# Router logits as f32 products with the transposed tokens stationary, tile by tile

### What does this kernel compute?

```python
def _moe_swiglu(h, router_w, router_b, w_gate, w_up, w_down):
    t = h.reshape(B * S, D)
    logits = (t @ router_w).astype(jnp.float32) + router_b.astype(jnp.float32)
    top_logits, top_idx = lax.top_k(logits, TOP_K)
    gates = jax.nn.softmax(top_logits, axis=-1)
    combine = jnp.einsum('tk,tke->te', gates, jax.nn.one_hot(top_idx, N_EXPERTS))
    y = jnp.zeros_like(t)
    for e in range(N_EXPERTS):
        y = y + combine[:, e:e + 1] * _swiglu(t, w_gate[e], w_up[e], w_down[e])
```

### Which lines change?

The tokens are no longer split and the router weights no longer padded and split. The PSUM transposes are copied to RT as f32, three by ScalarE and the last by VectorE. For each tile, right after its own transposes, eight products with a 128 x 128 block of RT stationary and the 8 router columns moving give the logits with tokens on the partitions, so the copy and the transposes back are gone.

```diff
--- before.py
+++ after.py
@@ -133,11 +133,8 @@
         IOT = at("IOT", [P, P], f32, C1)
         TRI = at("TRI", [P, 2 * P], f32, C1 + 512)
 
-        RTH = at("RTH", [P, KC, S], f32r, REST0 + 16384)
-        RTL = at("RTL", [P, KC, S], f32r, M0 + 8192)
+        RT = at("RT", [P, KC, S], f32, REST0 + 16384)
         RW = at("RW", [P, KC, NE], f32, C1 + 1536)
-        RWP = at("RWP", [P, KC, P], f32r, M1 + 4096)
-        LT = at("LT", [2 * NE, S], f32, M1 + 8192)
         RB = at("RB", [P, NE], f32, C1 + 1792)
         RC = at("RC", [P, TT, NE, NE], f32, M1 + 1024)
         RC2 = at("RC2", [P, TT, NE, NE], f32, M1 + 1536)
@@ -206,8 +203,8 @@
 
 
 
-        xs_done, rw_done, lg_done = sem("xs_done"), sem("rw_done"), sem("lg_done")
-        lt_done, ltt_done = sem("lt_done"), sem("ltt_done")
+        xs_done, lg_done = sem("xs_done"), sem("lg_done")
+        rt_act, rt_dve = sem("rt_act"), sem("rt_dve")
         le_done, ex8_done, pos_done, route_done = sem("le_done"), sem("ex8_done"), sem("pos_done"), sem("route_done")
 
 
@@ -262,7 +259,7 @@
         F_QB = F_X2 + 4
         F_X3 = F_QB + 2
 
-        TH = {F_X1: 0, F_H: 4, F_X2: 4 + 2 * (FULL + 1), F_X3: 8 + 2 * (FULL + 1)}
+        TH = {F_X1: 0, F_H: 4, F_X2: 4 + 2 * (FULL + 1)}
 
         def fbank(f):
             return PS[:, 4 + f % 4]
@@ -589,10 +586,6 @@
             hi(U_IN_B + 2)
             hi_fills(F_X2, XTH, range(2, 4))
 
-            act.wait_ge(r_in, 80)
-            act.wait_ge(rw_done, 1)
-            nc.scalar.activation(RWP[:, :, 0:NE], RW[:, :, :], ACT.Copy).then_inc(rw_done, 1)
-
             hi(U_IN_B + 3)
             panel_out(PAN_B, UF[:, :, :], 0)
             hi(U_IN_B + 4)
@@ -621,10 +614,18 @@
             hi_first(1)
             hi_first(2)
             deviation(2, 0)
+            def router_x(j):
+
+                tt, k = divmod(j, 2)
+                dst = RT[:, 4 * k:4 * k + 4, tt * P:(tt + 1) * P]
+                act.wait_ge(tp_done, F_X3 + j + 1)
+                nc.scalar.activation(dst, fill_view(F_X3 + j, dst), ACT.Copy).then_inc(rt_act, 1)
+
             act.wait_ge(used, U_MOE)
-            hi_fills(F_X3, RTH, range(0, 2))
+            router_x(0)
+            router_x(1)
             deviation(2, 1)
-            hi_fills(F_X3, RTH, range(2, 4))
+            router_x(2)
             for o in (3, 4, 5):
                 hi_first(o)
             act.wait_ge(le_done, 1)
@@ -959,11 +960,6 @@
             norm(1, 1, LNG, LNB, x_halves(1), X)
             lo_fills(F_X2, XTH, XTL, js=range(2, 4))
             lo(U_IN_B + 2)
-            nc.vector.memset(RWP[:, :, :].bitcast(f32), 0.0).then_inc(rw_done, 1)
-            dve.wait_ge(rw_done, 2)
-            nc.vector.tensor_tensor(RWP[:, :, NE:2 * NE], RW[:, :, :], RWP[:, :, 0:NE].bitcast(f32),
-                                    ALU.subtract).then_inc(rw_done, 1)
-
             lo(U_IN_B + 3)
             uv = UF[:, :, :].rearrange("p t (g c) -> p (t g) c", c=HD)
             dve.wait_ge(pan_free, PAN_B + 1)
@@ -1012,20 +1008,19 @@
             norm(2, 1, LNG, LNB, x_halves(1), XG)
 
 
-            lo_fills(F_X3, RTH, RTL)
+            last_x = RT[:, 4:8, P:2 * P]
+            dve.wait_ge(tp_done, F_X3 + 4)
+            nc.vector.tensor_copy(last_x, fill_view(F_X3 + 3, last_x)).then_inc(rt_dve, 1)
             link(nc.vector.memset(POSC[:, :, 0, :], -1.0))
 
             nc.vector.memset(POSC[:, :, 1, :], 0.0).then_inc(acc_done, 4)
             dve.wait_ge(acc_done, 4)
             lo_first(3)
             logit, rank, sel, ex, top = (RS[:, i] for i in (0, 1, 2, 3, 4))
+            dve.wait_ge(r_in, 80)
             dve.wait_ge(lg_done, 1)
-            nc.vector.tensor_copy(LT[:, :], PS[0:2 * NE, 0, 0:S]).then_inc(lt_done, 1)
-            dve.wait_ge(ltt_done, 1)
-            parts = PS[:, 1, 0:TT * 2 * NE].rearrange("p (t e) -> p t e", t=TT)
-            link(nc.vector.tensor_tensor(logit, parts[:, :, 0:NE], RB[:, :].unsqueeze(1).to_broadcast([P, TT, NE]),
-                                         ALU.add))
-            link(nc.vector.tensor_tensor(logit, parts[:, :, NE:2 * NE], logit, ALU.add))
+            link(nc.vector.tensor_tensor(logit, PS[:, 0, 0:TT * NE].rearrange("p (t e) -> p t e", t=TT),
+                                         RB[:, :].unsqueeze(1).to_broadcast([P, TT, NE]), ALU.add))
             mark(nc.vector.tensor_reduce(top[:, :, 0], logit, AX.X, ALU.max))
             for tt in range(TT):
                 this = logit[:, tt, :].unsqueeze(2).to_broadcast([P, NE, NE])
@@ -1447,19 +1442,16 @@
             pe.wait_ge(ol_done, 4 * NS)
             last_pair(U_OUT_B + 2, MIXH, MIXL, (4, 4), 4, ((0,), (2,)))
 
+            pe.wait_ge(r_in, 80)
             for tt in range(TT):
                 tile_fills(F_X3, XG, 2, tt)
-            pe.wait_ge(rw_done, 3)
-            pe.wait_ge(tp_free, F_X3 + 4)
-            for c in range(KC):
-                nc.tensor.matmul(PS[:, 0, 0:S], RWP[:, c, :], RTH[:, c, :], start=(c == 0), stop=False)
-                last = nc.tensor.matmul(PS[:, 0, 0:S], RWP[:, c, :], RTL[:, c, :], start=False, stop=(c == KC - 1))
+                pe.wait_ge(rt_act, 2 + tt)
+                for c in range(KC):
+                    if tt == TT - 1 and c == 4:
+                        pe.wait_ge(rt_dve, 1)
+                    last = nc.tensor.matmul(PS[:, 0, tt * NE:(tt + 1) * NE], RT[:, c, tt * P:(tt + 1) * P], RW[:, c, :],
+                                            start=(c == 0), stop=(c == KC - 1))
             last.then_inc(lg_done, 1)
-            pe.wait_ge(lt_done, 1)
-            for tt in range(TT):
-                last = nc.tensor.transpose(PS[:, 1, tt * 2 * NE:(tt + 1) * 2 * NE], LT[:, tt * P:(tt + 1) * P],
-                                           IDN[0:2 * NE, 0:2 * NE])
-            last.then_inc(ltt_done, 1)
             pe.wait_ge(le_done, 1)
             sel = RS[:, 2]
             ones, tri = TRI[:, P:2 * P], TRI[:, 0:P]
```

### What did one profiled run look like?

The page is one execution under the profiler, slowest core; times in us unless marked ns, Lnnn a source line. Parts: engine busy times, 40 slices in busy tenths (PEclk is TensorE's granted clock), DMA queues, the critical chain, the costliest instruction groups (busy, mean ns, idle before and its releaser), DMA issues.

```text
span 1526.7 us, 18962 instructions
## 1 busy us (share of the span) xinstructions
PE 1480.0 (97%) x6888; PEld 1222.3 (80%) x6888; DVE 1192.3 (78%) x938; ACT 911.7 (60%) x730; POOL 8.7 (1%) x19
## 2 busy tenths in 40 slices
PE   8999889999999799999999999999999999999997
PEld 6888777888867688888888888888888888888885
DVE  5445656555486688899899889989889989988995
ACT  5443544443345567677576767766767757676772
POOL 0000010000000000000000000000000000000000
PEclk9999999999999799999999999999999999999999
DMA  9644325554544489899879989989989997998992
GB/s 372 249 181 178 138 90 189 175 190 177 193 172 170 167 313 364 319 363 377 326 302 376 386 302 378 375 310 370 380 320 360 375 375 306 381 381 304 379 371 83
DMA packets 62406, 439.58 MB, mean 288 GB/s; under 512 B 7024, under 2 KB 7152, under 8 KB 10016
## 3 DMA queue, kind: packets, MB, share of 16 engines
q1 hardware_dynamic: 60912, 434.20, 74.4%
q0 software_dynamic: 1456, 4.85, 0.9%
HBM read 437.98 MB, written 1.05 MB: 288 GB/s over the span
## 4 chain that ended last, share of the span: by engine, by line
PE 90%; DVE 6%; ACT 2%; issue 1%; DMA 0%; SPq 0%; ACTq 0%; DVEq 0%
PE PS L1203 27%; PE PS L1205 27%; PE PS L1204 27%; PE PS L1480 2%; PE PS L1523 2%; PE PS L1211 1%; DVE LOE L1072 1%; ACT HI L642 1%; DVE X L846 1%; DVE SM L833 1%; DVE LOD L752 1%; DVE X L850 1%; DMA RAW<-in_w 0%; ACT PR L476 0%; PE PS L1424 0%
## 5 line engine op out<-in xcount | busy, mean ns | idle before, releaser
L642 ACT ACTIVATE HI<-RAW 128x2048 fp32r<-128x2048 f32 x328 | 599.7, 1918 | 2.2 <-PE PS L1205 2.2
L1072 DVE TENSOR_TENSOR LOD<-RAW,HI 128x2048 fp32r<-128x2048 f32 x163 | 368.0, 2286 | 36.1 <-ACT HI L642 36.1
L1072 DVE TENSOR_TENSOR LOE<-RAW,HI 128x2048 fp32r<-128x2048 f32 x165 | 369.2, 2285 | 11.4 <-ACT HI L642 11.4
L1203 PE MATMUL PS<-HI,XEH 128*128 128x512 f32 x896 | 354.4, 396 | 0.4
L1205 PE MATMUL PS<-HI,XEL 128*128 128x512 f32 x896 | 349.6, 390 | 0.0
L752 DVE TENSOR_TENSOR LOD<-RAW,HI 128x2048 fp32r<-128x2048 f32 x71 | 162.5, 2291 | 159.9 <-ACT HI L451 159.9
L451 ACT ACTIVATE HI<-RAW 128x2048 fp32r<-128x2048 f32 x71 | 135.9, 1914 | 190.5 <-PE PS L1205 185.2
L672 ACT ACTIVATE EHTH<-PS 128x512 fp32r<-128x512 f32 x56 | 33.5, 598 | 276.1 <-PE PS L1523 276.1
L1203 PEld LDWEIGHTS PS<-HI,XEH 128*128 128x128 f32 x896 | 168.3, 188 | 36.5 <-DVE LOE L1072 3.3
L1205 PEld LDWEIGHTS PS<-HI,XEL 128*128 128x128 f32 x896 | 168.1, 188 | 36.0
L1204 PE MATMUL PS<-LOE,XEH 128*128 128x512 f32 x480 | 187.1, 390 | 0.0
(11 more groups left out here) (208 smaller groups left out, 1591.3 us busy)
## 6 DMA issues: line engine op xcount, KB each, us to landing
RAW<-in_we SPq DMA_DIRECT2D x334, 1024.0 KB, 7.1
RAW<-in_w SPq DMA_DIRECT2D x71, 1024.0 KB, 4.8
EARLY<-in_we SPq DMA_DIRECT2D x2, 1024.0 KB, 7.7
RAW<-in_w SPq DMA_DIRECT2D x3, 512.0 KB, 8.4
MTF<-in_memt SPq DMA_DIRECT2D x4, 256.0 KB, 7.1
XTF<-in_xt SPq DMA_DIRECT2D x1, 1024.0 KB, 13.9
X<-in_x SPq DMA_DIRECT2D x1, 1024.0 KB, 19.6
LNG<-in_a_ln_g POOLq DMA_DIRECT2D x2, 512.0 KB, 4.4
```

The costliest lines, as they stand in the source:

```text
L642: nc.scalar.activation(HI[:, split_slot(o)], RAW[:, s], ACT.Copy).then_inc(hi_done, 1)
L1072: nc.vector.tensor_tensor(lo_slot(split_slot(o)), RAW[:, s], HI[:, split_slot(o)].bitcast(f32), ALU.subtract).then_inc(lo_done, 1)
L1203: nc.tensor.matmul(out, xh, wh, start=first, stop=False)
```

### How long did it take before?

| | |
|---|---|
| median of 3 runs | 1529.22 us (1528.53 to 1530.97) |
| profiled execution: time, span | 1528.87 us, 1526.7 us |
| PE busy | 1480.0 us (97%) |
| VectorE (DVE) busy | 1192.3 us (78%) |
| ScalarE (ACT) busy | 911.7 us (60%) |
| share of the chain that ended last, PE / DVE / ACT | 90% / 6% / 2% |

### What happened to the run time?

About level: a run takes 0.18% less time than it did.

The changed kernel takes 1526.0 us (1524.41 to 1526.77, 9 runs) against 1529.19 us (1527.1 to 1531.28, 9 runs) for the kernel before: a ratio of 0.9982, 95% interval 0.9974 to 0.999. The gain is clear of the noise, but no larger than the spread of one kernel's runs.

A forecast was written before the change was run, and what follows sets the result against it. The prediction took the serial chain from tile 1's norm through logits, ranks, slot map and gather to bound the experts' start. 1529.2 - 2.5 us, less a few tenths for small waits, gave 1526.4 us, range 1524.2 to 1528.3.

The forecast's parts named there:

- a pair of low-clock f32 passes at 0.43 us: Router products on TensorE: two 8-column f32 passes cost 0.43 us at low clock, so eight products about 3.4 us.
- near 508: Router, TensorE: at the low clock tile 1's eight f32 products would end near 508 us.
- way to the slower side: Router: f32 passes take double, logits end near 511.5 us, gather at low clock: 1532.5 us; slower by over 0.2%: 0.05.
- the case that the clock is not kept: Router at low clock: the logits' maximum starts near 508.9 us, 2.3 us earlier.
- 97% busy behind the router: Experts: TensorE is 97% busy after the logits' maximum, so what moves that moment moves the end.
- VectorE's split of the fourth expert unit: VectorE ahead of the logits: this 2.29 us split waits for ScalarE's high part, ending near 508.7 us.
- tile 0's products would keep TensorE's clock up: Router, idle stretch at 500 us: if clock kept, transposes take 1.09 instead of 1.98 us; gain about 2.8 us.
- the two cases: Router: maximum 2.3 us earlier at the low clock, or about 2.8 us gain if tile 0's products keep the clock.
- a few tenths for small waits that close: Unplaced small waits: a few tenths of a us taken off beyond the 2.5 us, giving 1526.4 us.
- counted as nothing: Router weights' memset and split at 437.8 us lie beside a busy TensorE; their removal was given no gain.

### Why was the prediction right, and where a step missed?

Distances are counted from the start of VectorE's last norm step for token tile 0, which comes just ahead of the router. The maximum of the logits, from which ranks, slot map, gather and experts follow in series, comes at 15.36 us before the change and at 12.84 us after it.

**The main cause.** The chain behind the start of the last tile's transposes got 2.52 us shorter: 8.58 us (502.65 to 511.23) before, 6.06 us (502.48 to 508.54) after. Taken apart from the two traces: the last products start 1.80 us instead of 3.48 us behind the start of those transposes, since they need neither a high part of all four PSUM fills of transposed tokens nor the subtractions from them (1.68 us); they run 3.58 instead of 3.77 us (0.19), because tile 0's half of them has already run under the norm of tile 1; and from their end to the maximum there are 0.68 instead of 1.33 us, without the copy and the transposes back (0.65). The measured gain is 1529.19 - 1526.0 = 3.2 us, by the ratio 0.9982 about 2.8 us with an interval of 1.5 to 4.0.

**It hangs on the order, tile by tile.** With the same f32 products, but all of them behind both tiles' transposes, the kernel took 1529.34 us (11 runs), 1.0002 times the kernel before (0.9993 to 1.0011), although split, copy and transposes back were still gone. Its 32 passes (two for each product) stood in the chain with 6.83 us: 3.06 us more than the old products, which ate up the 1.72 us saved ahead of them and the 1.01 us behind them. The f32 form alone is no gain: it is dearer for TensorE than the sixteen 256-column products it replaces (3.77 us), and pays only because half of it runs under the norm of tile 1.

With the split kept and the same order, tile by tile, the maximum of the profiled execution fell back to 15.42 us, and the median was 1527.6 us (10 runs, 0.9987 times the kernel before, 0.9978 to 0.9996). Of the 2.58 us lost in that trace against the changed kernel, 1.51 us came from tile 0's subtractions, which lay ahead of the norm of tile 1, 0.85 us from the later start of ScalarE's high part of the fourth expert unit, now behind a fourth copy out of PSUM, and 0.22 us from one more addition. With the f32 products kept and only their two operands swapped, so that the logits had to be copied and transposed back, that way back cost 0.78 us.

**The chain was costed closely.** The prediction took a pair of low-clock f32 passes at 0.43 us from rows of the kernel before, so 3.4 us for eight products; they took 3.58 us, and ended at 507.86 us where "near 508" was forecast. Its way to the slower side, passes at double that cost, did not come true. For the case that the clock is not kept, which is what happened, it put the maximum 2.3 us earlier; it came 2.52 us earlier. It called TensorE 97% busy behind the router, which is its share of the whole span; from 525 us on it was 991.06 of 1001 us, and from the first expert product to the end there were 1004.5 us before and 1004.7 us after. So what was gained ahead of the experts reached the end, as the prediction said.

**The bound was the one named.** The prediction said that VectorE's split of the fourth expert unit, and not the products, would hold the logits' sum. It did: the logits' sum, which stands behind that split in VectorE's program, started at 508.34 us, 0.48 us after the last product. Its start had been forecast near 508.7 us; of the difference, 0.17 us is that the whole router came earlier. Moving the split behind the slot map advanced the maximum by 0.34 us and gave 1525.34 us, a ratio of 0.9981, not to be told from the changed kernel's. So the bound is real and worth a third of a microsecond in the trace.

**What missed.** The prediction held it possible that tile 0's products would keep TensorE's clock up, and gave 2.8 us instead of 2.3 us of gain for that case. In the first profile of the changed kernel the granted clock fell from 1.0 (2.4 GHz) to 0.5 (1.2 GHz) between 500 and 501 us with TensorE at 1.00 busy, and tile 1's transposes took 1.97 us as before. In one execution with ten more wide products in the gap it fell between 501 and 502 us, with TensorE again at 1.00 busy, and they delayed tile 1 by 1.15 us. So an idle stretch is not needed for the fall, and filling it did not prevent it. The size of the term was right: in the one execution in which the clock held through tile 1's transposes (that with the operands swapped), ScalarE's high part of the fourth expert unit started 0.46 us earlier. What decides where the clock falls stays open. The Trainium skill, "TensorE: Matmul & The Clock Gate", section "What's actually happening", says that the monitor's window runs freely and isn't reset by the kernel. The traces are in line with that: with the same program the fall came within 5.3 us in one execution and at 6.1 us in another.

**Where luck came in.** The time of 1526.4 us was 1529.2 us less 2.5 us, a value between the two cases, and less "a few tenths for small waits that close". No wait closed: from the maximum to the start of the gather there were 5.26 us before and after. What did give 0.38 us more in the first profile was the gather, at 5.29 instead of 5.67 us up to the first expert product: the clock came back sooner, as an estimate from the granted clock of the slices 3.6 us behind the gather's start (0.79 at 517 to 518 us) instead of 4.4 us (0.55 at 520 to 521 us). In the second profile of the changed kernel it came back about 5.1 us behind that start, the gather took 6.01 us, and the first expert product came only 2.19 us earlier than before the change instead of 2.90. So that forecast and median lie within 0.4 us of each other is in part luck.

**The upstream work.** The memset and the split of the router weights at 437.8 us were counted as nothing. Tile 0's norm step came 0.17 us earlier without them, less than the 2.16 us by which two executions of one kernel differ there, so no more can be read from it.

### What carries over to other kernels?

Before costing a cheaper form of a product, ask which part of it can start before the last input is ready: a form that costs TensorE nearly twice the time (6.83 against 3.77 us) still won, since half of it moved under another engine's work. A split on the engine that also makes the next input has to go somewhere: here, ahead of that input, it delayed it by 1.51 us, and in the kernel before, behind it, the products waited for it. When a few microseconds are at stake, measure distances inside the trace from a landmark just ahead of the change: the distance to the maximum agreed to 0.01 us between two profiles whose times differed by 2.6 us. That holds only as far as the clock is the same in both: one step further, at the first expert product, they differed by 0.71 us.

### What did the runs show of the hardware?

- Two executions of one program differ by clock dips away from the change: a granted clock of 0.83 in the stretch of 430 to 440 us in one profile of the changed kernel and 1.00 in the other, with 2.16 us between them at the router. The nine timed runs are in line with it: the four with a mean clock of 0.993 or 0.994 took 1524.41 to 1524.96 us, the five with 0.991 or 0.992 took 1526.0 to 1526.77 us.
- An f32 pass at the low clock took 3.58 / 16 = 0.22 us with 128 columns stationary and 8 moving, and 3.50 / 16 = 0.22 us with 8 stationary and 128 moving. Swapping the two operands left its cost as it was. At full clock sixteen passes of the first kind took 1.95 us, 0.12 us each.
- The weight load followed the stationary columns: 186 to 338 ns for 128 of them (the short ones at full clock, the long ones at the low one), 85 to 138 ns for 8. The Trainium skill, "TensorE: Matmul & The Clock Gate", section "LDWEIGHTS (loading the stationary operand)", gives columns / 1.2 in ns, by which 128 columns would be, as an estimate, 107 ns. The direction agrees; for these f32 loads the measured 186 ns and more decide.
- The rate of TensorE's transposes is the clock's: eight took 1.09 us where it held and 1.97 us where it had fallen.
